# A two-layer hybrid trunk: the mixer's first three projections on x times the norm weights, with the inverse norm applied at eviction

### What is the reference?

```python
def rms_norm(x, w, eps=NORM_EPS):
    x32 = x.astype(F32)
    y = x32 * lax.rsqrt(jnp.mean(x32 * x32, axis=-1, keepdims=True) + eps)
    return (y * w.astype(F32)).astype(x.dtype)

def swiglu(x, w_gate, w_up, w_down):
    return (jax.nn.silu(x @ w_gate) * (x @ w_up)) @ w_down
...
    for l in range(DEPTH):
        x = x + 0.5 * swiglu(rms_norm(x, ffn1_norm[l]), ffn1_w_gate[l], ffn1_w_up[l], ffn1_w_down[l])
        x = x + hybrid_mixer(
            rms_norm(x, mix_norm[l]), positions, w_in[l],
...
        x = x + 0.5 * swiglu(rms_norm(x, ffn2_norm[l]), ffn2_w_gate[l], ffn2_w_up[l], ffn2_w_down[l])
    return rms_norm(x, final_norm)
```

### What was edited?

- `ba`, `qkv0` and `qkv1` are multiplied with x times the norm weights `nm`, whose high and low parts (`xrh`, `xrl`, over the places of `ret` and `qkv`) are made while the down units end. VectorE multiplies the inverse norm in when it evicts these three units; before, ScalarE copied them out.
- The column sums run before tile 5 of the first two units, the inverse norm at the start of the second half of `qkv0`, into two banks; the normed x is made meanwhile, for `qkv2` and all later units.
- ScalarE converts two weight pieces ahead of the square root and of the inverse norm.
- Feed-forward 1 puts five units, not four, ahead of the work on the parameters.
- The table parts stand one to a unit; the last four (8 to 11) come in `dn1_0`, and ScalarE's sine stands behind piece `dn1_0.3` in place of `dn1_0.2`.

Left out below are the counts of semaphores and the shifted unit numbers between the parameter steps.

```diff
+LATE_PROJ = ["ba", "qkv0", "qkv1"]
...
+        xrh, xrl = two("xrh", KD, dt=F32R, over="ret"), two("xrl", KD, dt=F32R, over="qkv")
...
-        inv_bank = psum[5]
+        inv_bank, norm_bank = psum[5], psum[4]
...
+                elif unit in LATE_PROJ:
+                    high, low = xrh, xrl
...
+                if f == "m":
+                    pe.wait_ge(*since("inv_rms", 1))
...
+                    if f == "m":
+                        mm(norm_bank[:, j * P:(j + 1) * P], inv_rms[:, j:j + 1].to_broadcast([P, P]), ident, start=True, stop=True)
...
-            ffn(1, 0)
-            keep_busy(3)
-            pe.wait_ge(*since("inv_rms", 1))
-            inverse_norms("m")
-
-            first_two(["ba", "qkv0"], norm_tile, 7)
-            for unit in PROJ[2:8]:
+            ffn(1, None)
+            first_two(["ba", "qkv0"], lambda k: since("scaled", KD + k + 1), 0,
+                      early={5: lambda: late_sums(0)}, late={0: lambda: late_inverse("m")})
+            pair("qkv1")
+            half("qkv2", 0, {k: lambda k=k: pe.wait_ge(*norm_tile(k)) for k in range(KD)})
+            half("qkv2", 1)
+            for unit in PROJ[4:8]:
...
+                    if which == 0:
+                        high_scaled(xrh, "nm", range(tiles.start, tiles.stop))
...
-            silus(1, range(0, 4))
+            silus(1, range(0, 5))
...
-            split_to(piece_at("dn1_0.2") + 1)
+            silus(1, range(9, MF))
+            split_to(piece_at("dn1_0.3") + 1)
             act.wait_ge(S("turns"), 1)
...
             squares(0)
+            split_to(split[0] + 1)
             rms(0)
-            high_inputs("m")
+            split_to(split[0] + 1)
+            copy_inverse(2)
+            high_inputs()
 
 
             split_to(piece_at("qkv1.0") + 1)
-            act.wait_ge(S("main"), main.ready("ba"))
-            A(tmpB[:, 0, :], main.bank("ba")[:, 0:SEQ], ACT.Identity, bias=par_("dtb")).then_inc(S("main_act"), 1)
-            act.wait_ge(S("main_act"), main.taken("ba"))
+            act.wait_ge(S("main_dve"), main.taken("ba"))
+            link(A(tmpB[:, 0, :], tmpB[:, 0, :], ACT.Identity, bias=par_("dtb")))
             link(A(tmpF[:, 0, :], tmpB[:, 0, :], ACT.Abs))
             split_to(piece_at("qkv1.1") + 1)
             link(A(tmpF[:, 0, :], tmpF[:, 0, :], ACT.Exp, scale=-1.0))
-            split_to(piece_at("qkv2.0") + 1)
+            split_to(piece_at("lx.0") + 1)
             A(tmpF[:, 1, :], tmpF[:, 0, :], ACT.Ln, bias=1.0).then_inc(S("ln1p"), 1)
             A(tmpB[:, 1, :], tmpB[:, 0, :], ACT.Tanh, scale=0.5).then_inc(S("ln1p"), 1)
+            split_to(piece_at("lx.1") + 1)
+
             def first_taps(i):
-                act.wait_ge(S("main_act"), main.taken(f"qkv{i}"))
+                if i < 2:
+                    act.wait_ge(S("main_dve"), main.taken(f"qkv{i}"))
+                    act.wait_ge(S("main"), main.ready("qkv1"))
+                else:
+                    act.wait_ge(S("main_act"), main.taken(f"qkv{i}"))
                 for t in (2 * i, 2 * i + 1):
                     last = A(qkv[:, t, :], qkvp[:, t, 0:SEQ], ACT.Identity, scale=par_("gconv", t, t + 1))
                 last.then_inc(S("taps"), 1)
 
             for i in range(3):
                 ahead(f"qkv{i}")
-                act.wait_ge(S("main"), main.ready(f"qkv{i}"))
-                A(qkvp[:, 2 * i:2 * i + 2, 3:], halves(main.bank(f"qkv{i}")[:]), ACT.Identity).then_inc(S("main_act"), 1)
+                if i == 2:
+                    act.wait_ge(S("main"), main.ready(f"qkv{i}"))
+                    A(qkvp[:, 2 * i:2 * i + 2, 3:], halves(main.bank(f"qkv{i}")[:]), ACT.Identity).then_inc(S("main_act"), 1)
...
-            def normed(norm, wname):
-                dve.wait_ge(S("main"), main.ready(f"inv{norm}"))
-                ps = main.bank(f"inv{norm}")
+            def normed(wname, n):
+                dve.wait_ge(*since("inverse", n))
                 for k in range(KD):
-                    last = V.scalar_tensor_tensor(flat8[:, k, :], x[:, k, :], par_(wname, k, k + 1), ps[:, 0:SEQ], ALU.mult, ALU.mult)
-                    last.then_inc(*((S("xf"), 1) if k < KD - 1 else (S("main_dve"), 1)))
+                    if k == 4:
+                        split_to(piece_at("qkv1.1") + 1)
+                    V.scalar_tensor_tensor(flat8[:, k, :], x[:, k, :], par_(wname, k, k + 1), norm_bank[:, 0:SEQ], ALU.mult, ALU.mult).then_inc(S("xf"), 1)
...
-            up(1, [0, 1, 2, 3])
+            up(1, [0, 1, 2, 3, 4])
...
-            turn_tables(1)
-            for m in range(13, MF):
+            for m in range(14, MF):
                 up(1, [m])
-                for part in {16: (5, 6), 17: (7,), 18: (8,), 19: (9, 10), 20: (11,), 21: ()}.get(m, (m - 11,)):
-                    turn_tables(part)
-            down("dn1_", 0.5, between=None if Now.layer else rope_turns)
-
-
+                if m < MF - 1:
+                    turn_tables(m - 13)
+            split_to(piece_at("dn1_0.2") + 1)
+            turn_tables(8)
+            turn_tables(9)
+            split_to(piece_at("dn1_0.3") + 1)
+            turn_tables(10)
+            turn_tables(11)
+            down("dn1_", 0.5, low=lambda ks: low_scaled("m", "nm", ks), between=None if Now.layer else rope_turns)
+            split_to(piece_at("qkv1.0") + 1)
             inverted(0)
-            normed("m", "nm")
-            split_to(piece_at("qkv1.1") + 1)
+            normed("nm", 2)
+            dve.wait_ge(*since("inv_copied", 2))
+            dve.wait_ge(S("main"), main.ready("ba"))
+            V.tensor_tensor(tmpB[:, 0, :], main.bank("ba")[:, 0:SEQ], invb, ALU.mult).then_inc(S("main_dve"), 1)
             split_to(piece_at("qkv2.0") + 1)
 
+            def late_evicted(i):
+                dve.wait_ge(S("main"), main.ready(f"qkv{i}"))
+                V.tensor_tensor(qkvp[:, 2 * i:2 * i + 2, 3:], halves(main.bank(f"qkv{i}")[:]), over(invb, 2), ALU.mult).then_inc(S("main_dve"), 1)
+
+            late_evicted(0)
+            split_to(piece_at("qkv2.1") + 1)
+            late_evicted(1)
+            split_to(piece_at("lx.0") + 1)
...
-            split_to(piece_at("lx.0"))
+            split_to(piece_at("lx.1") + 1)
...
```

More of the change, by code:

```diff
@@ L147 @@
 MAIN = ([(f"gu1_{m}", "dve") for m in range(MF)] + [(f"dn1_{j}", "dve") for j in ("0", "1", "2", "3a", "3b")]
-        + [("invm", "dve")] + [(n, "act") for n in PROJ] + [(f"g{i}", "act") for i in range(16)]
+        + [(n, "dve" if n in LATE_PROJ else "act") for n in PROJ] + [(f"g{i}", "act") for i in range(16)]
         + [(f"mg{m}{ab}", "dve") for m in range(KD) for ab in "ab"] + [(f"wo{i}", "dve") for i in ("0", "1", "2", "3a", "3b")]
@@ L201, in taken @@
         return self.up_to(self.at(name))
-PER_LAYER = {"xf": KD - 1, "xh": 3 * KD, "scaled": 2 * KD, "gated": 2 * MF, "inverse": 2, "inv_copied": 2, "hh": 2 * MF, "hidden": 2 * MF, "squares": 15, "sums": 3, "rms": 3, "inv_rms": 3, "normed_dve": KD // 2, "normed_pool": KD // 2, "lowc": 2 * LEVELS, "sum_high": KD, "summed": KD, "merged": KD, "s5s": NST, "s5x": NST, "s5y": NST, "pool": NST}
+PER_LAYER = {"xf": KD, "xh": 4 * KD, "scaled": 3 * KD, "gated": 2 * MF, "inverse": 3, "inv_copied": 3, "hh": 2 * MF, "hidden": 2 * MF, "squares": 15, "sums": 3, "rms": 3, "inv_rms": 3, "normed_dve": KD // 2, "normed_pool": KD // 2, "lowc": 2 * LEVELS, "sum_high": KD, "summed": KD, "merged": KD, "s5s": NST, "s5x": NST, "s5y": NST, "pool": NST}
 def trunk(nc, weights, params, consts, positions, x_in, y_out):
@@ L430, in sync_layer @@
                     sp.wait_ge(*since("hh", MF + MF // 2))
-                    sp.wait_ge(*since("scaled", 2 * KD))
+                    sp.wait_ge(*since("scaled", 3 * KD))
                     Now.layer += 1
@@ L481, in sum_of_last @@
                 last.then_inc(S("sums"), 1)
[L483 to L488, removed]
             def half(unit, o, at={}):
@@ L528, in late_inverse @@
             def late_inverse(f):
-                if f == 2:
+                if f == "m":
+                    pe.wait_ge(*since("inv_rms", 1))
+                elif f == 2:
                     pe.wait_ge(*since("inv_rms", 2))
@@ L544, in first_two @@
             def first_two(units, arrived, wait, bank=4, early={}, mid={}, late={}):
-                high, low = (mgh, mgl) if units[0] == "wo0" else (xh, xl)
+                high, low = {"wo0": (mgh, mgl), "ba": (xrh, xrl)}.get(units[0], (xh, xl))
                 banks = [main_bank(u) for u in units]
@@ L563, in ffn @@
                 units = [f"gu{f}_0", f"gu{f}_1"]
-                scaled = lambda k: since("scaled", KD * (f - 1) + k + 1)
+                scaled = lambda k: since("scaled", 2 * KD * (f - 1) + k + 1)
                 if f == 2:
@@ L923, in squares @@
                     act.wait_ge(S("main_dve"), main.taken(unit))
+                    if which == 0:
+                        high_scaled(xrh, "nm", range(tiles.start, tiles.stop))
                     if which == 1:
```

(54 more changed lines are left out.)

### Where does the old version spend its time?

How to read it: one execution, slowest core, us unless ns; L and a number is a source line. 1 busy time by engine, 2 the same in 40 slices (tenths; PEclk the granted TensorE clock), 3 DMA queues, 4 the chain that set the end, 5 groups by cost and what they waited for, 6 DMA issues and landing times. The chain is left out here.

```text
span 1333.0 us, 27445 instructions
## 1 busy us (share of the span) xinstructions
PE 1301.6 (98%) x11728; PEld 1266.9 (95%) x11728; DVE 930.6 (70%) x1435; ACT 659.6 (49%) x953; POOL 230.0 (17%) x183
## 2 busy tenths in 40 slices
PE   8999999999999999999999999999999999999997
PEld 8899999998888999999999999999978899999997
DVE  5788675896857866666658885567788588566654
ACT  6544646753234464444455446477422455544542
POOL 1000011004834610000100000100166263000000
PEclk9999999999999999999999999999999999999999
DMA  5655564544132556556545555545422345455562
GB/s 196 239 170 198 188 195 140 173 155 132 65 127 95 168 174 197 187 188 228 190 159 190 190 184 195 176 152 166 159 96 73 120 141 185 160 186 187 181 216 91
DMA packets 61465, 220.24 MB, mean 165 GB/s; under 512 B 6944, under 2 KB 7200, under 8 KB 60960
## 3 DMA queue, kind: packets, MB, share of 16 engines
q1 hardware_dynamic: 61344, 218.50, 49.6%
HBM read 217.42 MB, written 1.05 MB: 164 GB/s over the span
## 5 line engine op out<-in xcount | busy, mean ns | idle before, releaser
L447 PE MATMUL bank<-xh,whi 128*128 128x256 f32 x2256 | 638.4, 283 | 8.6 <-DVE wlo L1303 7.5
L448 PE MATMUL bank<-xl,whi 128*128 128x256 f32 x2256 | 631.2, 280 | 0.0
L449 PE MATMUL bank<-xh,wlo 128*128 128x256 f32 x2256 | 630.9, 280 | 0.0
L1303 DVE TENSOR_TENSOR wlo<-raw,whi 128x1024 fp32r<-128x1024 f32 (+1 forms) x384 | 469.2, 1245 | 229.3 <-ACT whi L905 227.9
L905 ACT ACTIVATE whi<-raw 128x1024 fp32r<-128x1024 f32 (+1 forms) x414 | 419.8, 1035 | 176.6 <-PE bank L449 98.1
L447 PEld LDWEIGHTS bank<-xh,whi 128*128 128x128 f32 x2256 | 425.1, 188 | 15.5 <-issue 8.4
L448 PEld LDWEIGHTS bank<-xl,whi 128*128 128x128 f32 x2256 | 425.2, 188 | 0.2
L449 PEld LDWEIGHTS bank<-xh,wlo 128*128 128x128 f32 x2256 | 425.0, 188 | 0.0
L449 PE MATMUL bank<-hh,wlo 128*128 128x256 f32 x704 | 197.0, 280 | 0.0
L447 PE MATMUL bank<-hh,whi 128*128 128x256 f32 x704 | 196.7, 279 | 0.0
L448 PE MATMUL bank<-hl,whi 128*128 128x256 f32 x704 | 196.6, 279 | 0.0
(11 more groups left out here) (366 smaller groups left out, 1445.8 us busy)
## 6 DMA issues: line engine op xcount, KB each, us to landing
raw<-weights SPq DMA_DIRECT2D x350, 512.0 KB, 3.8
raw<-weights SPq DMA_DIRECT2D x64, 448.0 KB, 4.0
cst<-consts SPq DMA_DIRECT2D x1, 1088.0 KB, 8.2
par<-params SPq DMA_DIRECT2D x1, 1072.5 KB, 8.7
par<-params SPq DMA_DIRECT2D x1, 1060.5 KB, 9.5
x<-x_in SPq DMA_DIRECT2D x2, 512.0 KB, 7.7
y_out<-ret SPq DMA_DIRECT2D x4, 256.0 KB, 2.3
ropec<-positions SPq DMA_DIRECT2D x1, 128.0 KB, 8.7
```

The source lines that it names most:

```text
L447: mm(out, w[0], a[0], start=start, stop=False)
L448: mm(out, w[0], a[1], start=False, stop=False)
L449: return mm(out, w[1], a[0], start=False, stop=stop)
L1303: V.tensor_tensor(slot(wlo, i), slot(raw, i), r32(slot(whi, i)), ALU.subtract).then_inc(S("low_dve"), 1)
```

### How fast was the old version?

| what | before |
|---|---|
| time, median of 3 runs | 1333.64 us (1330.99 to 1337.56) |
| profiled execution, its own time | 1334.75 us |
| its span | 1333.0 us |
| TensorE busy | 1301.6 us, 98% |
| VectorE busy | 930.6 us, 70% |
| ScalarE busy | 659.6 us, 49% |
| GpSimd busy | 230.0 us, 17% |
| granted TensorE clock, mean | 0.996 |
| TensorE idle before L447, and what ended most of it | 8.6 us, VectorE's low parts (L1303) |

### What was predicted before the run?

The prediction took TensorE, busy 98% of the span, as the bound. It summed 1333.6 - 9.4 - 3.5 + 8.9 + 2 = 1331.6 us and took 1330 us for overlapping stalls, range 1321 to 1337.

### Did it help?

Change in run time: +0.52%.

The changed kernel took 1341.39 us (median of 6 runs, 1336.89 to 1343.86) beside 1334.31 us of the kernel before (6 runs): ratio 1.0052, 95% interval 1.0033 to 1.0071. It is slower by 0.5%, some 7 us. The profiled execution was the fastest of the six, 1336.89 us.

The account below looks back on a forecast made before the run.

Parts of the forecast that it names:

- the two gains: After feed-forward 1, 9.4 us in two layers; at a weight piece in layer 0, 3.5 us.
- both losses: Late weight pieces in the first down unit, about 8.9 us in two layers; ahead of ly, about 1 us a layer.
- the seam: Between feed-forward 1 and the mixer: products follow at once while the norm chain runs beneath, winning 4.7 us a layer.
- the parameters: Layer 0: one more unit covers TensorE's 3.3 us wait for a piece VectorE splits late, winning 3.5 us with the ramp.
- TensorE waits about 3.1 us a layer for dn1_0.4: First down unit: sine tables delay this piece; with 0.7 to 2 us of later waits, about 8.9 us lost in two layers.
- About 1 us a layer is lost at ly: Mixer: ba, qkv0, qkv1 scaled behind eight normed tiles start ScalarE's softplus chain and ly's pieces late, about 1 us a layer.
- The stalls partly cover one another: Whole kernel: because stalls overlap, the summed 1331.6 us was taken as 1330 us.
- It would end slower if VectorE starved qkv2 and the convolution: After the feed-forward, VectorE, nearly full, might starve these by 4 us a layer: about 1338 us; chance of slower 0.09.

Follow-up runs that it names:

- the second trace: The changed kernel run once more, unaltered, for another profile and its granted clock: median 1341.45 us, ratio 1.0052 to the kernel before.

### Why was the prediction wrong?

The prediction took 1330 us, 1321 to 1337, and held a change of more than 0.5% to the slow side for unlikely (0.09). Measured were 1341.39 us against 1334.31, a ratio of 1.0052. It had the two gains, the place of both losses and why the two weight pieces come late; what failed was the price of the new waits: it took their length alone, and left out the lower clock behind them.

**The main cause.** The last four sine-table parts, moved into the first down unit, hold ScalarE back: it waits for them, runs the sine, and only then converts the weight piece that TensorE needs next. With only this undone, those parts back between the gate-and-up units and the sine back behind the third piece, the kernel took 1331.39 us instead of 1341.4. The new waits, 7.1 us in dn1_0 and 4.0 us at ly, about eat up what the seam (7.6 us) and the parameters (4.4 us) gave; most of what is left as slowdown is the lower clock after these waits: with the same idle stretches filled by useless matmuls, and the pieces as late as ever, the kernel took 1335.77 us, 5.7 us less.

**Step by step.**

- *The seam gives 4.7 us a layer.* It gave about 3.8. The gap between the last product of the feed-forward and the first of the mixer fell from 5.51 to 0.12 us, but the products now stop for 0.8 us at the column sums (208.32 to 209.12) and for 0.8 us at the inverse norm into two banks (211.32 to 212.13): 5.4 - 1.6 us, where 0.6 had been put for both.
- *The parameters give 3.5 us in layer 0.* From the third to the last gate-and-up unit layer 0 became 4.7 us shorter (4.1 in the second trace): the 3.3 us wait shrank to 1.35 (1.76) us, a wait of 0.55 us at 97 us went, and so did the clock of 0.74 and 0.84 that the kernel before shows from 44 to 52 us, where its wait ends at 45.12. With the table parts put back among these units 3.4 us of it are left.
- *TensorE waits about 3.1 us a layer for dn1_0.4, the fifth piece of the first down unit.* It did, 3.08 and 3.10 us, and with the waits behind it 7.1 us in both layers, where 8.9 was forecast. The narrow cause was shown: with ScalarE's order altered and VectorE's table parts left in place, the waits in that unit fell to 0.2 us each and the time to 1334.08 us.
- *About 1 us a layer is lost at ly.* It was 2.0 us in each layer. The first piece of the unit ly stands in ScalarE's program behind the softplus chain, which starts at 219.41 us, after the eight normed tiles, and keeps ScalarE busy until it converts that piece, in the pair from 231.63 us; with the piece split earlier the kernel took 1337.60 us, 3.8 us less.
- *The stalls partly cover one another, so less than the sum.* This is the step that failed. Its terms price the new waits, 8.9 and 2 us, at their length and full clock, while the 3.3 us wait that goes was priced with the ramp after it. Summed with the measured sizes, 1334.3 - 7.6 - 4.4 + 7.1 + 4.0, they give 1333.4 us: the errors in size nearly cancel, and 8.0 us are missing. Most of that is the clock: in the second trace of the changed kernel (1338.98 us) it fell to 0.50 (1.2 GHz) from 152 to 156 us, behind a wait of 3.1 us, and to 0.57 and 0.62 behind the 2.0 us waits at ly. The granted clock of the changed kernel's runs is 0.990, that of the kernel before 0.995: 0.005 of 1340 us is 6.7 us, as an estimate, and filling gave back 5.7 (4.7 by the ratios). The other 2 to 3 us stay open; 1.2 of them show in the filled kernel's trace, where a later piece of the first down unit costs 1.75 us instead of 0.55.
- *It would end slower if VectorE starved qkv2 and the convolution.* It did not: no wait for qkv2 or for the convolution shows.

The Trainium skill, in "TensorE: Matmul & The Clock Gate", section "HAM oscillation — how this bites in real kernels", tells that a TensorE that waits for data may be throttled again, so that the products after the wait start at the lower clock. The trace agrees, with 0.50 behind the 3.1 us wait. But it did not come every time: the first trace of the same kernel was at 1.00 behind the waits of 2.0 us at ly and behind that of 3.10 us in layer 1, and the runs of that kernel spread from 1336.9 to 1343.9 us.

### What carries over to other kernels?

Moving work into a stretch where an engine has idle time is safe only if nothing that waits for it in order feeds the bottleneck: look for the next instruction that an engine cannot run because it waits for the moved work, and for who needs that one. Price a new stall of the bottleneck at its length plus the low clock that may follow it; the kernel before, whose seam kept TensorE busy with fillers, paid only the length, with a clock of 1.00 from 204 to 212 us. And a gain made early can be lost again behind it: with both late pieces mended, of 12.5 us won by the middle of layer 1, 3.2 were left at the end of the one trace taken, in which TensorE then waited 1.4 and 2.5 us for VectorE.

### What did the runs show that was not expected?

- A filler call of 128 x 128 in float32 appears as two matmul instructions: 24 calls are 48 instructions and run 5.52 us, 13 are 26 and run 3.06 us, so 0.112 us each.
- Which waits are followed by the lower clock differs between executions of the same kernel: behind the 2.0 us wait at ly in layer 0 it was 1.00 in one trace and 0.57 (236 to 240 us) in another, with the times 1336.9 and 1339.0 us. One profile, above all the fastest one, does not show what the median pays.
